# Stick-breaking attention and a PEER expert layer on one core: the sample triangles, the gate product and sixteen row blocks are moved

## The chip, the cores and the metric

The kernel runs on one core of a Trainium2 chip. The metric is the device time of one launch in microseconds (us); lower is better. TensorE multiplies, VectorE (DVE), ScalarE (ACT) and GpSimd (POOL) work elementwise, and SyncE (SP) issues most transfers, in the order of its program.

## The reference, cut to what matters

One step of a hybrid encoder for a prompt of 512 frames and 32 sample frames (544 columns), model width 2048, all in float32. The two parts that the change touches:

```python
def sb_block(q, k, v, q_pos, k_pos):          # 8 heads of 128
    z = einsum('bqhd,bkhd->bhqk', q, k) * (SB_HEAD_DIM ** -0.5)
    mask = (k_pos[None, :] < q_pos[:, None])[None, None]
    log_keep = where(mask, log_sigmoid(-z), 0.0)
    log_after = cumsum(log_keep, axis=3, reverse=True) - log_keep
    w = where(mask, exp(log_sigmoid(z) + log_after), 0.0)
    return einsum('bhqk,bkhd->bqhd', w, v)
...
    mixed = (sigmoid(gate_sb) * (o_sb @ w_branch_sb)
             + sigmoid(gate_rw) * (o_rw @ w_branch_rw))
...
def one_block(args):                          # PEER: 128 experts picked for each token, of 16384
    xb, ib, gb = args
    h = gelu(einsum('nkd,nd->nk', take(u_tab, ib, axis=0), xb))
    return einsum('nk,nkd->nd', gb * h, take(v_tab, ib, axis=0))
```

Between the attention and the experts lie an RWKV-7 branch, the merge, the output projection, norms and the top-k retrieval.

## The kernel before, in words

**Products.** A float32 product is made of three products of rounded parts: `W.hi` and `W.lo` are the high and low part of a weight unit (1 MB, 16 blocks of 128x128) that SP loads into `raw`, ACT rounds (line 150, or 164 by halves) and POOL subtracts (line 154, or 168). Two units are in flight. A unit over 544 columns is 96 matmuls.

**Attention** (`attention`, a loop over 8 heads). For each head TensorE projects q, k, v (`project(0..2)`, line 236), makes the scores z, and projects one unit of gates (`project(3)`), while ACT and DVE turn z into `SPL`, the log-keep terms (`sp_ready`). Then `tri` adds the triangle sums over `SPL` to the scores, in three banks: A (blocks 3 and 1), B (block 2 and the five sample blocks), C (block 0). ACT takes the exponential of each bank into `WT` (line 627), DVE masks the diagonal blocks (line 668), and TensorE makes the outputs (lines 576 to 580). The last bank's exponential and all masks come before the first output. ACT's sigmoid of the gates (line 618) and its rounding of the next weight unit stand between the log-keep terms and the exponentials.

**Rows.** The experts that one token group picks are later gathered by row from `u_d`, a copy of the table u with each 128x2048 block turned. `Rows` does a turn in three steps: SP loads 1 MB (line 204), DVE transposes it (line 210), SP stores it in four pieces of 256 KB (line 220). `store` waits on SP until that turn is done, so all that SP issues after it waits too. The 128 blocks are spread over stages: 64 in the attention (8 for each head), 32 in rwkv, 8 in the mix, 24 in the output projection.

**First expert stage** (`experts`, 22 groups, `first_groups` on SP). For a group, TensorE makes 16 products of 6 matmuls into four banks in turn, and DVE adds each to `H` (line 2214). A bank is free again when its add is done. At the start of group g, before the adds of g, DVE makes the coefficients of group g+1: `scale` (line 2197) needs the gates `Ge` and, by way of an ACT copy, the stored values `GE`. SP loads these: `kept(m)` is two loads into `GE`, `gates(m)` one load of 416 KB in short runs into `Ge`, then two weight units of group m. SP issues those of group g+2 while TensorE is on group g.

Of the kernel before, what the change touches and what calls it, by code (L numbers as in the profile page):

```python
# [14 lines left out]
P = 128  # L15
# [35 lines left out]

AT_ROWS, RW_ROWS, MX_ROWS, WO_ROWS = 64, 32, 8, 24
GBUF = 3
# [191 lines left out]
def build(nc, A, O):  # L245
    ctx = ExitStack()
    with ctx:
# [35 lines left out]
        with ExitStack() as back:  # L283
            sbk = lambda n, s, d=F32: back.enter_context(nc.sbuf_tensor(n, s, d))

            hh, hl = sbk("hh", [P, KB, T], F32R), sbk("hl", [P, KB, T], F32R)
            load_h = lambda a, b: h_d[a:b].rearrange("k p t -> p k t")
            rows = mix(nc, S, A, W.phase(base["mix"]), [A["w_out"][0], A["w_out"][1]], acc, psS, psR, hh, hl, gates_d, o_d, u_d, rows,
                       lambda pe: unit_product(pe, W.phase(base["out"]), 0, acc[0], hh, hl))
            with ExitStack() as ctx2:  # L290
                X = ctx2.enter_context(nc.sbuf_tensor("X2", [P, KB, T], F32))
                out_projection(nc, S, A, W.phase(base["out"]), [A["u"][0], A["u"][1]], acc, psS, hh, hl, X, u_d, rows)
                W2 = W.phase(base["n2"])

                def two_units(pe):
                    for c in range(2):
                        yield from dense_product(pe, W2, c, acc[c][:, 0, 0:TD], hh, hl)
                norm(nc, S, "n2", A, par, eps, psS, X, C_N2, hi=hh, lo=hl, keep=load_h, summed=True, W=W2, then=two_units,
                     following=[A["w_q"][0], A["w_q"][1]])
            IDX, GT = sbk("IDX", [P, P], U32), sbk("GT", [P, P])  # L300
            with ExitStack() as picks:
                IT = picks.enter_context(nc.sbuf_tensor("IT", [P, 3, TD], F32))
                iota = picks.enter_context(nc.sbuf_tensor("iota", [P, P], F32))
                retrieval(nc, S, A, W.phase(base["retrieval"]), [A["u"][TAIL], A["u"][TAIL + 1]], acc, psS, psR, hh, hl, IT, iota, IDX, GT, pre_d)
                gate_matrix(nc, S, A, W.phase(base["gates"]), [A["u"][PRE - 2], A["u"][PRE - 1]], acc, psS, psR, hh, hl, IT, iota, g_d, pre_d)
            H = sbk("H", [P, KB, T])
            experts(nc, S, A, W.phase(base["experts"]), accs, psS, psR, H, load_h, hh, hl, IDX, GT, g_d, pre_d, u_d)
            norm(nc, S, "nf", A, par, eps, psS, H, C_NF, out=O["yT"], summed=True)
# [138 lines left out]
def attention(nc, S, A, O, W, ahead, acc, psS, psR, xh, xl, gates_d, o_d, u_d):  # L447
# [3 lines left out]
    with ExitStack() as ctx:  # L451
# [5 lines left out]
        NA, SPL, WT = sb("NA", [P, ZN]), sb("SPL", [P, ZN]), sb("WT", [P, ZN])  # L457
        GB, OT = sb("GB", [P, T]), sb("OT", [P, T])
        UI, UO = sb("at_UI", [P, 2, D]), sb("at_UO", [P, 2, D])
        TURNS = AT_ROWS // HEADS  # L460
# [16 lines left out]

        UNITS = 4
        block = ctx.enter_context(nc.Block())

        @block.sync
        def _(sp):
# [13 lines left out]
            def head(i, last):  # L496
# [7 lines left out]
                for u in range(2):  # L504
                    W.load(sp, ahead[u] if last else row(A["w_in"], i + 1 + 8 * u), 4 + u, UNITS, i)
                    turned(i, last, (4 + 2 * u, 5 + 2 * u))
            with sp.Fori(0, HEADS - 1) as i:
# [11 lines left out]
        def _(pe):  # L519
            pe.sem_inc(S["at_o_ready"], 1)  # L520

            def head(i, first):
# [7 lines left out]
                if first:  # L530
                    pe.wait_ge(S["at_cst"], 64)
                    pe.wait_ge(S["pad_set"], 1)

# [19 lines left out]
                mm.then_inc(S["vt_ready"], 1)  # L553
                project(3)
                pe.wait_ge(S["vtm_evac"], 2 * i + 1)
# [11 lines left out]
                tri(lambda b: z_at(2, b * P), (2, 3), cols)  # L567
                for b in range(5):
                    mm = tri(lambda _: zbank["B"][:, 256 + 32 * b:288 + 32 * b], range(b, 5), smp)
                mm.then_inc(S["tri_ready"], 1)  # L570
                tri(lambda b: z_at(0, b * P), (0, 1, 2, 3), cols).then_inc(S["tri_ready"], 1)

                pe.wait_ge(S["vtm_evac"], 2 * i + 2)
                pe.wait_ge(S["wt_ready"], 4 * i + 4)
                for kb in range(4):
                    pe.matmul(psR[:, 1, kb * P:SEQ], VTM[:, kb, :], WT[:, cols(kb)], start=kb == 0, stop=kb == 3,
                              skip_group_check=True)
                for b in range(4):
                    pe.matmul(psS[:, 0, 0:DEC], CV[:, b, :], WT[:, smp(b)], start=b == 0, stop=False)
                pe.matmul(psS[:, 0, 0:DEC], VTM[0:DEC, 4, :], WT[0:DEC, smp(4)], start=False,  # L580
                          stop=True).then_inc(S["at_o_ready"], 1)
            head(0, True)
# [4 lines left out]
        def _(act):  # L587
# [3 lines left out]
            act.sem_inc(S["gate_stored"], 16)  # L591
            act.sem_inc(S["o_stored"], 16)

            with act.Fori(0, HEADS) as i:
# [13 lines left out]
                for n, b in enumerate("ABC"):  # L608
# [6 lines left out]

                W.wait_used(act, 3, UNITS, i)
                act.wait_ge(S["gate_stored"], 16 * i + 16)
                act.activation(GB[:, :].rearrange("p (h t) -> p h t", h=2), acc[1][:, :, 0:H2],
                               ACT.Sigmoid).then_inc(S["at_acc_free"], 1)
                act.wait_ge(S["at_acc_free"], UNITS * i + 6)  # L620
                act.dma_start(gates_d[bass.ds(i, 1)].rearrange("a p n -> (a p) n"), GB[:, :]).then_inc(S["gate_stored"], 16)
                W.split_hi(act, 5, UNITS, i)
                act.wait_ge(S["vt_ready"], 2 * i + 2)
                act.activation(VTM[0:DEC, 4, :], psR[0:DEC, 1, 0:P], ACT.Copy).then_inc(S["vtm_evac"], 1)
                for n, b in enumerate("ABC"):
                    act.wait_ge(S["tri_ready"], 3 * i + n + 1)
                    act.activation(WT[:, zcols[b]], zbank[b], ACT.Exp).then_inc(S["wt_exp"], 1)
                act.wait_ge(S["at_o_ready"], i + 2)
                act.wait_ge(S["o_stored"], 16 * i + 16)
# [11 lines left out]
        def _(dve):  # L641
            dve.memset(KT[:, T:SEQ + P], 0.0).then_inc(S["pad_set"], 1)
            R.start(dve)
            dve.wait_ge(S["at_cst"], 64)
            with dve.Fori(0, HEADS) as i:
# [12 lines left out]
                R.turn(dve, TURNS - 1, i)  # L658
                dve.wait_ge(S["wt_exp"], 3 * i + 3)
                n = 0  # L660
                for at, parts in ((ZCOL[3], 2 * P), (ZCOL[2], P), (ZCOL[0], P), (ZS + 128, DEC)):
                    s = slice(at, at + parts)
                    if parts == 2 * P:
                        out = WT[:, s].rearrange("p (a n) -> p a n", a=2)
                        m = before[:, :].unsqueeze(1).to_broadcast([P, 2, P])
                    else:
                        out, m = WT[:, s], before[:, 0:parts]
                    dve.scalar_tensor_tensor(out, out, 1.0, m, ALU.min, ALU.mult).then_inc(S["wt_ready"], 1)
# [744 lines left out]
def out_projection(nc, S, A, W, ahead, acc, psS, mh, ml, X, u_d, before):  # L1413

    with ExitStack() as ctx:
# [70 lines left out]
        def _(dve):  # L1486
# [4 lines left out]
            for q in range(4):  # L1491
                dve.wait_ge(S[f"n1loaded{q}"], 32)
                with dve.Fori(2 * q, 2 * q + 2) as i:
                    for u in range(N):
# [3 lines left out]
                        for c in range(1 + u):  # L1498
                            R.turn(dve, u + c, i)


def retrieval(nc, S, A, W, ahead, acc, psS, psR, hh, hl, IT, iota, IDX, GT, pre_d):
# [362 lines left out]

def experts(nc, S, A, W, accs, psS, psR, H, load_h, hh, hl, IDX, GT, g_d, pre_d, u_d):


    with ExitStack() as ctx:
# [21 lines left out]
        v_bank = lambda d, per: v_banks[d % 3] if per == N else accs[:, d % 4, 0:TD]  # L1891
        early = R[:, 2, 0:2 * TD].rearrange("p (k t) -> p k t", k=2)

        gathers, phases = [], []
# [18 lines left out]
        def _(sp):  # L1913
# [31 lines left out]

            def first_groups(i, last=False):
                if last:
# [3 lines left out]
                for h in range(2):  # L1951
                    v_unit(START + 2 + h, i, 2 * i + 1, h, 4)
                if not last:
                    kept(2 * i + 2)
                    gates(2 * i + 2, 0, 4 * i + 4)
                    for h in range(2):
                        v_unit(START + 4 + h, i, 2 * i + 2, h, 4)
                else:
                    gates(FIRST, 0, 2 * FIRST)
                    for h in range(2):  # L1960
                        W.load(sp, A["u"][PRE + h], C0 + h)
            with sp.Fori(0, FIRST // 2 - 1) as i:
                first_groups(i)
# [21 lines left out]
        def _(pool):  # L1985
# [18 lines left out]
            for c in range(2, C0 + 2):  # L2004
                for h in range(2):
                    lo(c, h)
                if c == 6:
                    pool.wait_ge(S["ex_early_kept"], 16 * START)
                    gather(GBUF)
            for j, (in_u, in_v, _) in enumerate(phases):  # L2010
# [172 lines left out]
        def _(dve):  # L2183
            dve.sem_inc(S["ex_coef"], 2)
            dve.sem_inc(S["ex_added"], 4)
            dve.sem_inc(S["gx_done"], GBUF)
            gates_stored(dve)
            dve.wait_ge(S["ex_ident"], 1)
# [52 lines left out]
            for g in range(FIRST):  # L2241
                if g + 1 < FIRST:
                    coefficients(g + 1)
                for h in range(2):
                    add(h, START + 2 * g + h, g, 4)

# [99 lines left out]
```

## Time and profile before

| what | us |
|---|---|
| median of 3 runs (4902.51 to 4907.39) | 4905.48 |
| the profiled execution | 4909.79 |
| its span, first to last instruction | 4907.8 |
| attention, first transfer to last output | 56 to 602 |
| first expert stage, first product to the last of 22 groups | about 2864 to 3300 |

In the rows of the timeline the first number is the start in us and the second the time; "[2.21 <-DVE WT L668]" is idle time before it and what ended it; x is how many instructions a row merges. A float32 matmul that isn't split shows as two records.

### The profile page before, as it was taken

The numbers are of one execution on the slowest core, as the hardware profiler recorded it, in microseconds if no ns is written. First come the engines' busy times: TensorE is split into PE (matmuls) and PEld (weight loads), VectorE is DVE, ScalarE is ACT, GpSimd is POOL, SyncE is SP. The second block draws the span as 40 slices with busy tenths as digits, with TensorE's granted clock in tenths as the row PEclk, the third lists the DMA queues.
The fourth block names the chain that finished last, engine by engine and source line by source line (L and its number), as shares of the span: only waits on it lengthen the run. The fifth ranks groups of instructions, "written<-read, shape, count | busy, mean of one in ns | idle before, by whom it ended". The sixth has DMA issues, their size and how long they took to land. (4 is left out here: it accounts for less than half of the span.)

```text
span 4907.8 us, 88494 instructions
## 1 busy us (share of the span) xinstructions
PE 4659.1 (95%) x34180; PEld 4466.3 (91%) x34180; DVE 2975.8 (61%) x4754; ACT 1393.5 (28%) x1798; POOL 2246.7 (46%) x865
## 2 busy tenths in 40 slices
PE   7999989999999898979999989999999999999997
PEld 6999888888888798979998989999999999999997
DVE  3333245555555432349977946656777777777777
ACT  3323322222222221222223333332233333223322
POOL 2222222222122132324443345556778877877876
PEclk8999999999999999989999999999999999999999
DMA  6999833333333477842333465547888888888884
GB/s 243 334 337 332 305 129 133 133 132 124 132 130 132 137 218 257 303 166 103 106 117 138 193 247 156 166 146 252 308 302 296 308 300 294 307 308 293 306 299 169
DMA packets 344264, 1078.81 MB, mean 220 GB/s; under 512 B 99457, under 2 KB 154113, under 8 KB 264961
## 3 DMA queue, kind: packets, MB, share of 16 engines
q1 hardware_dynamic: 292272, 784.66, 46.4%
q0 software_dynamic: 36864, 268.45, 14.6%
q10 hardware_dynamic: 14928, 22.84, 1.3%
q8 instruction: 150, 2.46, 0.2%
q14 instruction: 50, 0.40, 0.0%
HBM read 877.69 MB, written 198.14 MB: 219 GB/s over the span
## 5 line engine op out<-in xcount | busy, mean ns | idle before, releaser
L154 POOL TENSOR_TENSOR wlo<-raw,whi 128x2048 fp32r<-128x2048 f32 x174 | 802.0, 4610 | 2060.9 <-ACT whi L150 1762.2
L168 POOL TENSOR_TENSOR wlo<-raw,whi 128x1024 fp32r<-128x1024 f32 x424 | 1043.3, 2461 | 501.3 <-ACT whi L164 494.9
L164 ACT ACTIVATE whi<-raw 128x1024 fp32r<-128x1024 f32 x424 | 449.6, 1060 | 1012.1 <-PE psS L236 379.0
L236 PE MATMUL accs<-xh,whi 128*128 128x272 f32 x2624 | 579.0, 302 | 55.8 <-POOL wlo L154 26.4
L2232 DVE SCALAR_TENSOR_TENSOR Y<-R,HD,Y 128x2048 f32<-128x2048 f32 x127 | 440.2, 3466 | 234.4 <-DMA R<-in_v,IDX 229.6
L236 PE MATMUL accs<-xh,wlo 128*128 128x272 f32 x2624 | 548.0, 291 | 0.8 <-issue 0.8
L236 PE MATMUL accs<-xl,whi 128*128 128x272 f32 x2624 | 547.1, 290 | 0.0
L236 PE MATMUL accs<-hh,whi 128*128 128x272 f32 (+1 forms) x1696 | 466.7, 324 | 47.1 <-POOL wlo L154 23.0
L236 PEld LDWEIGHTS accs<-xh,whi 128*128 128x128 f32 x2624 | 416.1, 190 | 82.8 <-issue 37.0
L236 PE MATMUL psS<-hh,wlo 128*128 128x416 f32 x1344 | 475.4, 354 | 0.0
L236 PE MATMUL psS<-hh,whi 128*128 128x416 f32 x1344 | 472.1, 351 | 0.0
L236 PE MATMUL psS<-hl,whi 128*128 128x416 f32 x1344 | 470.1, 350 | 0.0
L236 PE MATMUL accs<-hh,wlo 128*128 128x272 f32 (+1 forms) x1696 | 452.9, 316 | 0.0
L236 PE MATMUL accs<-hl,whi 128*128 128x272 f32 (+1 forms) x1696 | 450.7, 315 | 0.0
L236 PEld LDWEIGHTS accs<-xh,wlo 128*128 128x128 f32 x2624 | 416.4, 191 | 1.2 <-issue 1.2
L236 PEld LDWEIGHTS accs<-xl,whi 128*128 128x128 f32 x2624 | 417.3, 191 | 0.0
L150 ACT ACTIVATE whi<-raw 128x2048 fp32r<-128x2048 f32 x174 | 332.4, 1911 | 144.0 <-DMA raw<-in_w_out 72.2
L236 PEld LDWEIGHTS accs<-hh,whi 128*128 128x128 f32 x1696 | 292.7, 191 | 58.6 <-POOL wlo L154 24.9
L236 PE MATMUL psR<-chi,whi 128*128 128x416 f32 x924 | 329.7, 357 | 0.1
L210 DVE STREAM_TRANSPOSE at_UO<-at_UI 128x2048 f32<-128x2048 f32 x64 | 147.6, 2309 | 295.3 <-DMA at_UI<-in_u 295.3
L236 PE MATMUL psR<-chi,wlo 128*128 128x416 f32 x924 | 325.9, 353 | 0.0
L236 PE MATMUL psR<-clo,whi 128*128 128x416 f32 x924 | 323.2, 350 | 0.0
(399 smaller groups left out, 9439.8 us busy)
## 6 DMA issues: line engine op xcount, KB each, us to landing
raw<-in_u SPq DMA_DIRECT2D x128, 1024.0 KB, 4.9
raw<-in_v SPq DMA_DIRECT2D x128, 1024.0 KB, 5.8
raw<-in_w_in SPq DMA_DIRECT2D x82, 1024.0 KB, 8.7
at_UI<-in_u SPq DMA_DIRECT2D x64, 1024.0 KB, 9.0
u_d<-at_UO SPq DMA_DIRECT2D x256, 256.0 KB, 6.2
g_d<-STG SPq DMA_DIRECT2D x8, 3328.0 KB, 10.3
Ge<-g_d SPq DMA_DIRECT2D x64, 416.0 KB, 10.8
wo_UI<-in_u SPq DMA_DIRECT2D x24, 1024.0 KB, 8.6
```

The source lines that it names most:

```text
L150: act.activation(self.hi[:, c % 2, :], self.raw[:, c % 2, :], ACT.Copy).then_inc(self.hi_done, 2)
L154: pool.tensor_tensor(self.lo[:, c % 2, :], self.raw[:, c % 2, :], self.hi[:, c % 2, :].bitcast(F32), ALU.subtract).then_inc(self.split_don ...
L164: act.activation(self.half(self.hi, c, h), self.half(self.raw, c, h), ACT.Copy).then_inc(self.hi_done, 1)
L168: pool.tensor_tensor(self.half(self.lo, c, h), self.half(self.raw, c, h), self.half(self.hi, c, h).bitcast(F32), ALU.subtract).then_inc(se ...
L210: dve.transpose(self.uo(b).rearrange("p (e k j) -> p e k j", e=4, j=32), self.ui(a).rearrange("p (k e j) -> p e k j", e=4, j=32)).then_inc ...
L236: mm = pe.matmul(out, w(k), x(k, n), start=a, stop=z)
L2232: dve.scalar_tensor_tensor(Y[:, :], r, HD[:, x:x + 1], Y[:, :], ALU.mult, ALU.add).then_inc(S["gx_done"], 1)
```

## The change

Attention: (1) the five sample triangles, before 15 products (30 records) of 32 columns, become one product of 160 columns with the triangle and four with the ones matrix, whose moving operand is a sample block repeated by a stride of zero. (2) `project(3)` stops after 13 of its 16 blocks; the last three follow the triangles. (3) The outputs start when bank A is masked, go in the order 3, 1, 2, samples, 0, and DVE masks each bank behind its exponential. (4) On ACT the sigmoid of the gates and the rounding behind it move behind the exponentials, and a one-column Exp ahead of them loads the table. (5) Six blocks of u are turned for each head, not eight. Experts: (6) the 16 blocks left over are turned in groups 0 to 15 of the first expert stage, through `R[:, 0]` and `R[:, 1]`: SP loads the first ahead of the loop; after the weight units of group g+1 it stores the block of group g and loads the next; DVE turns it between the two halves of the adds of group g. (7) GpSimd's first three gathers are issued 30 weight units later.

```diff
-AT_ROWS, RW_ROWS, MX_ROWS, WO_ROWS = 64, 32, 8, 24
+AT_ROWS, RW_ROWS, MX_ROWS, WO_ROWS, EX_ROWS = 48, 32, 8, 24, 16
...
-                    turned(i, last, (4 + 2 * u, 5 + 2 * u))
+                    turned(i, last, (4 + u,))
...
-                project(3)
+                pe.wait_ge(S["at_acc_free"], UNITS * i + 4)
+                gate = unit_product(pe, W, 3, acc[1], xh, xl, UNITS, i)
+                for _ in range(KB - BEHIND):
+                    next(gate)
...
-                for b in range(5):
-                    mm = tri(lambda _: zbank["B"][:, 256 + 32 * b:288 + 32 * b], range(b, 5), smp)
+                pe.matmul(zbank["B"][:, 256:416], cst["negtri"][:, :], SPL[:, ZS:ZS + 160], start=False, stop=False,
+                          skip_group_check=True)
+                for b in range(1, 5):
+                    mm = pe.matmul(zbank["B"][:, 256:256 + 32 * b].rearrange("p (c t) -> p c t", c=b), cst["negones"][:, :],
+                                   SPL[:, smp(b)].unsqueeze(1).to_broadcast([P, b, DEC]), start=False, stop=False,
+                                   skip_group_check=True)
                 mm.then_inc(S["tri_ready"], 1)
                 tri(lambda b: z_at(0, b * P), (0, 1, 2, 3), cols).then_inc(S["tri_ready"], 1)
-
+                for mm in gate:
+                    pass
+                mm.then_inc(W.used, 2)
...
                 pe.wait_ge(S["vtm_evac"], 2 * i + 2)
-                pe.wait_ge(S["wt_ready"], 4 * i + 4)
-                for kb in range(4):
...
+                pe.wait_ge(S["wt_ready"], 4 * i + 1)
+                for kb in (3, 1):
+                    outputs(kb)
+                pe.wait_ge(S["wt_ready"], 4 * i + 3)
+                outputs(2)
                 for b in range(4):
                     pe.matmul(psS[:, 0, 0:DEC], CV[:, b, :], WT[:, smp(b)], start=b == 0, stop=False)
...
+                pe.wait_ge(S["wt_ready"], 4 * i + 4)
+                outputs(0).then_inc(S["at_o_ready"], 1)
...
-                W.wait_used(act, 3, UNITS, i)
-                act.wait_ge(S["gate_stored"], 16 * i + 16)
-                act.activation(GB[:, :].rearrange("p (h t) -> p h t", h=2), acc[1][:, :, 0:H2],
-                               ACT.Sigmoid).then_inc(S["at_acc_free"], 1)
...
+                act.activation(warm[:, :], warm[:, :], ACT.Exp, scale=0.0).then_inc(S["at_warmed"], 1)
...
+                W.wait_used(act, 3, UNITS, i)
+                act.wait_ge(S["gate_stored"], 16 * i + 16)
+                act.activation(GB[:, :].rearrange("p (h t) -> p h t", h=2), acc[1][:, :, 0:H2],
+                               ACT.Sigmoid).then_inc(S["at_acc_free"], 1)
+                W.split_hi(act, 5, UNITS, i)
...
                 R.turn(dve, TURNS - 1, i)
-                dve.wait_ge(S["wt_exp"], 3 * i + 3)
...
+                for n, at, parts in ((1, ZCOL[3], 2 * P), (2, ZCOL[2], P), (2, ZS + 128, DEC), (3, ZCOL[0], P)):
+                    dve.wait_ge(S["wt_exp"], 3 * i + n)
...
+        RG = 2
+        ROWS = Rows(S, A, u_d, lambda b: R[:, 0, :], lambda b: R[:, 1, :], before, 1, RG, EX_ROWS // RG, 1, 1)
...
-            def first_groups(i, last=False):
+            def first_groups(i, last=False, turns=False, more=False):
...
                 for h in range(2):
                     v_unit(START + 2 + h, i, 2 * i + 1, h, 4)
+                if turns:
+                    ROWS.store(sp, 0, i)
+                    ROWS.load(sp, 1, i)
                 if not last:
                     kept(2 * i + 2)
                     gates(2 * i + 2, 0, 4 * i + 4)
                     for h in range(2):
                         v_unit(START + 4 + h, i, 2 * i + 2, h, 4)
+                    if turns:
+                        ROWS.store(sp, 1, i)
+                        if more:
+                            ROWS.load(sp, 2, i)
...
+            ROWS.load(sp, 0)
...
-                if c == 6:
+                if c == START + 4 * (EX_ROWS // RG) + 2:
                     pool.wait_ge(S["ex_early_kept"], 16 * START)
+                    ROWS.finish(pool)
                     gather(GBUF)
...
-                for h in range(2):
-                    add(h, START + 2 * g + h, g, 4)
+                add(0, START + 2 * g, g, 4)
+                if g < EX_ROWS:
+                    ROWS.turn(dve, g)
+                add(1, START + 2 * g + 1, g, 4)
```

## Rows read from the trace of the kernel before

**Rows 1.** The page: TensorE's busy time and instructions.
```profile
PE 4659.1 (95%) x34180; PEld 4466.3 (91%) x34180; DVE 2975.8 (61%) x4754; ACT 1393.5 (28%) x1798; POOL 2246.7 (46%) x865
```

**Rows 2.** Waits of TensorE: us in total, times, longest.
```profile
PE psR L576 <- DVE WT L668: 16.3, 8, 2.3
```

**Rows 3.** Timeline of TensorE, end of the fourth head to the next head.
```profile
320.29 0.31 PE L562 MATMUL psS<-SPL,at_negtri 128*128 128x32 f32 x2
...
323.56 1.10 PE L562 MATMUL psR<-SPL,at_negtri 128*128 128x512 f32 x2
...
324.50 1.46 PE L562 MATMUL psR<-SPL,at_negones 128*128 128x384 f32 x6
...
328.17 3.65 PE L576 MATMUL psR<-WT,VTM 128*128 128x512 f32 x8 [2.21 <-DVE WT L668]
...
333.31 0.52 PE L236 MATMUL accs<-xh,whi 128*128 128x272 f32 x2
```

**Rows 4.** Windows: length, busy us of each engine, PEclk (granted clock), DMA share, GB/s.
```profile
331.00:332.00 1.00, 1.00 (x6) 0.91 (x5) 0.00 (x0) 0.00 (x0) 0.00 (x0) 0.50 0.80 336
...
599.00:600.00 1.00, 1.00 (x6) 0.68 (x5) 0.00 (x0) 0.00 (x0) 0.00 (x0) 1.00 0.00 0
...
2864.00:2868.00 4.00, 4.00 (x12) 3.86 (x13) 0.00 (x0) 0.00 (x0) 0.00 (x0) 0.50 0.94 299
```

**Rows 5.** Timeline, last head: its first outputs and ACT's copy behind them.
```profile
597.91 1.42 PE L576 MATMUL psR<-WT,VTM 128*128 128x512 f32 x3 [1.74 <-DVE WT L668]
...
601.49 0.60 ACT L630 ACTIVATE OT<-psR 128x512 f32<-128x512 f32 x1 [4.69 <-PE psS L580]
```

**Rows 6.** Timeline of DVE and POOL, end of the fourth head.
```profile
314.17 1.00 DVE L656 TENSOR_TENSOR SPL<-SPL,at_before 128x128 f32<-128x128 f32 x5
...
322.73 4.51 POOL L154 TENSOR_TENSOR wlo<-raw,whi 128x2048 fp32r<-128x2048 f32 x1 [13.10 <-ACT whi L150]
```

**Rows 7.** First expert stage: timeline of DVE and SP, and a wait (2900 to 3200).
```profile
3007.42 1.10 DVE L2197 TENSOR_TENSOR psS<-psS,Ge 128x416 f32<-128x416 f32 x2 [0.98 <-ACT psS L2115]
...
3009.61 2.76 DVE L2214 TENSOR_TENSOR H<-accs,H 128x416 f32<-128x416 f32 x5
...
3015.11 0.59 DVE L2214 TENSOR_TENSOR H<-accs,H 128x416 f32<-128x416 f32 x1 [0.54 <-PE accs L236]
...
3025.75 1.10 DVE L2197 TENSOR_TENSOR psS<-psS,Ge 128x416 f32<-128x416 f32 x2 [0.98 <-ACT psS L2115]
...
3010.21 0.94 SPq L1933 DMA_DIRECT2D GE<-pre_d  x2
3011.40 0.40 SPq L1928 DMA_DIRECT2D Ge<-g_d  x1
...
PEld accs L236 <- DVE H L2214: 4.0, 16, 0.3
```

**Rows 8.** DMA issues, 2900 to 3250: count, size, median us to landing.
```profile
Ge<-g_d SPq DMA_DIRECT2D x19, 416.0 KB, 6.6
```

**Rows 9.** Timeline of SP and DVE, fifth head: a store, a load, its turn.
```profile
334.60 3.87 SPq L220 DMA_DIRECT2D u_d<-at_UO  x4
338.67 0.68 SPq L204 DMA_DIRECT2D at_UI<-in_u  x1
...
346.68 2.31 DVE L210 STREAM_TRANSPOSE at_UO<-at_UI 128x2048 f32<-128x2048 f32 x1 [11.99 <-DMA at_UI<-in_u]
```

**Rows 10.** Timeline of SP and DVE in the mix: store, gates, their first use.
```profile
1689.02 2.11 SPq L220 DMA_DIRECT2D u_d<-OF  x4
...
1691.81 0.93 SPq L1327 DMA_DIRECT2D G<-gates_d  x2
...
1698.43 0.72 DVE L1401 TENSOR_TENSOR G<-psS,G 128x544 f32<-128x544 f32 x1 [0.24 <-DMA G<-gates_d]
```

**Rows 11.** Timeline of TensorE and DVE, start of the first expert stage.
```profile
2863.76 0.69 PE L236 MATMUL psR<-hh,whi 128*128 128x416 f32 x1 [7.34 <-PEq L1759]
...
2895.62 1.10 DVE L2197 TENSOR_TENSOR psS<-psS,Ge 128x416 f32<-128x416 f32 x2 [11.68 <-DMA Ge<-g_d]
```

More of the change, by code:

```diff
@@ L291, in build @@
                 X = ctx2.enter_context(nc.sbuf_tensor("X2", [P, KB, T], F32))
-                out_projection(nc, S, A, W.phase(base["out"]), [A["u"][0], A["u"][1]], acc, psS, hh, hl, X, u_d, rows)
+                rows = out_projection(nc, S, A, W.phase(base["out"]), [A["u"][0], A["u"][1]], acc, psS, hh, hl, X, u_d, rows)
                 W2 = W.phase(base["n2"])
@@ L306, in build @@
             H = sbk("H", [P, KB, T])
-            experts(nc, S, A, W.phase(base["experts"]), accs, psS, psR, H, load_h, hh, hl, IDX, GT, g_d, pre_d, u_d)
+            experts(nc, S, A, W.phase(base["experts"]), accs, psS, psR, H, load_h, hh, hl, IDX, GT, g_d, pre_d, u_d, rows)
             norm(nc, S, "nf", A, par, eps, psS, H, C_NF, out=O["yT"], summed=True)
@@ L458, in attention @@
         GB, OT = sb("GB", [P, T]), sb("OT", [P, T])
+        warm = sb("at_warm", [P, 1])
         UI, UO = sb("at_UI", [P, 2, D]), sb("at_UO", [P, 2, D])
@@ L476, in smp @@
             return slice(ZS + 32 * b, ZS + 32 * b + 32)
-        UNITS = 4
+        UNITS, BEHIND = 4, 3
         block = ctx.enter_context(nc.Block())
@@ L531, in head @@
                     pe.wait_ge(S["at_cst"], 64)
-                    pe.wait_ge(S["pad_set"], 1)
+                    pe.wait_ge(S["pad_set"], 2)
                 pe.wait_ge(S["at_acc_free"], UNITS * i + 4)
@@ L567, in head, with outputs @@
                 tri(lambda b: z_at(2, b * P), (2, 3), cols)
-                for b in range(5):
-                    mm = tri(lambda _: zbank["B"][:, 256 + 32 * b:288 + 32 * b], range(b, 5), smp)
+                pe.matmul(zbank["B"][:, 256:416], cst["negtri"][:, :], SPL[:, ZS:ZS + 160], start=False, stop=False,
[4 more added lines that the diff above has]
+                                   skip_group_check=True)
                 mm.then_inc(S["tri_ready"], 1)
                 tri(lambda b: z_at(0, b * P), (0, 1, 2, 3), cols).then_inc(S["tri_ready"], 1)
-                pe.wait_ge(S["vtm_evac"], 2 * i + 2)
-                pe.wait_ge(S["wt_ready"], 4 * i + 4)
-                for kb in range(4):
-                    pe.matmul(psR[:, 1, kb * P:SEQ], VTM[:, kb, :], WT[:, cols(kb)], start=kb == 0, stop=kb == 3,
-                              skip_group_check=True)
+                for mm in gate:
+                    pass
+                mm.then_inc(W.used, 2)
+                def outputs(kb):
+                    return pe.matmul(psR[:, 1, kb * P:SEQ], VTM[:, kb, :], WT[:, cols(kb)], start=kb == 3, stop=kb == 0,
+                                     skip_group_check=True)
+                pe.wait_ge(S["vtm_evac"], 2 * i + 2)
+                pe.wait_ge(S["wt_ready"], 4 * i + 1)
[3 more added lines that the diff above has]
+                outputs(2)
                 for b in range(4):
                     pe.matmul(psS[:, 0, 0:DEC], CV[:, b, :], WT[:, smp(b)], start=b == 0, stop=False)
-                pe.matmul(psS[:, 0, 0:DEC], VTM[0:DEC, 4, :], WT[0:DEC, smp(4)], start=False,
-                          stop=True).then_inc(S["at_o_ready"], 1)
+                pe.matmul(psS[:, 0, 0:DEC], VTM[0:DEC, 4, :], WT[0:DEC, smp(4)], start=False, stop=True)
+                pe.wait_ge(S["wt_ready"], 4 * i + 4)
+                outputs(0).then_inc(S["at_o_ready"], 1)
             head(0, True)
@@ L592, in _ @@
             act.sem_inc(S["o_stored"], 16)
+            act.wait_ge(S["pad_set"], 2)
             with act.Fori(0, HEADS) as i:
@@ L614, in _ @@
                 act.activation(NA[:, :], NA[:, :], ACT.Ln, bias=1.0).then_inc(S["act_sp"], 1)
-                W.wait_used(act, 3, UNITS, i)
-                act.wait_ge(S["gate_stored"], 16 * i + 16)
-                act.activation(GB[:, :].rearrange("p (h t) -> p h t", h=2), acc[1][:, :, 0:H2],
-                               ACT.Sigmoid).then_inc(S["at_acc_free"], 1)
-                act.wait_ge(S["at_acc_free"], UNITS * i + 6)
-                act.dma_start(gates_d[bass.ds(i, 1)].rearrange("a p n -> (a p) n"), GB[:, :]).then_inc(S["gate_stored"], 16)
-                W.split_hi(act, 5, UNITS, i)
+                act.activation(warm[:, :], warm[:, :], ACT.Exp, scale=0.0).then_inc(S["at_warmed"], 1)
+                act.wait_ge(S["at_warmed"], i + 1)
                 act.wait_ge(S["vt_ready"], 2 * i + 2)
@@ L627, in _ @@
                     act.activation(WT[:, zcols[b]], zbank[b], ACT.Exp).then_inc(S["wt_exp"], 1)
+                W.wait_used(act, 3, UNITS, i)
[3 more added lines that the diff above has]
+                W.split_hi(act, 5, UNITS, i)
+                act.wait_ge(S["at_acc_free"], UNITS * i + 6)
+                act.dma_start(gates_d[bass.ds(i, 1)].rearrange("a p n -> (a p) n"), GB[:, :]).then_inc(S["gate_stored"], 16)
                 act.wait_ge(S["at_o_ready"], i + 2)
@@ L642, in _ @@
             dve.memset(KT[:, T:SEQ + P], 0.0).then_inc(S["pad_set"], 1)
+            dve.memset(warm[:, :], 0.0).then_inc(S["pad_set"], 1)
             R.start(dve)
@@ L658, in _ @@
                 R.turn(dve, TURNS - 1, i)
-                dve.wait_ge(S["wt_exp"], 3 * i + 3)
-                n = 0
-                for at, parts in ((ZCOL[3], 2 * P), (ZCOL[2], P), (ZCOL[0], P), (ZS + 128, DEC)):
+                for n, at, parts in ((1, ZCOL[3], 2 * P), (2, ZCOL[2], P), (2, ZS + 128, DEC), (3, ZCOL[0], P)):
+                    dve.wait_ge(S["wt_exp"], 3 * i + n)
                     s = slice(at, at + parts)
@@ L1499, in _ @@
                             R.turn(dve, u + c, i)
+    return R.after
 def retrieval(nc, S, A, W, ahead, acc, psS, psR, hh, hl, IT, iota, IDX, GT, pre_d):
@@ L1863, in _, with experts @@
                 token_block(i, 1)
-def experts(nc, S, A, W, accs, psS, psR, H, load_h, hh, hl, IDX, GT, g_d, pre_d, u_d):
+def experts(nc, S, A, W, accs, psS, psR, H, load_h, hh, hl, IDX, GT, g_d, pre_d, u_d, before):
     with ExitStack() as ctx:
@@ L1961, in first_groups @@
                         W.load(sp, A["u"][PRE + h], C0 + h)
-            with sp.Fori(0, FIRST // 2 - 1) as i:
+            ROWS.load(sp, 0)
+            with sp.Fori(0, EX_ROWS // RG - 1) as i:
+                first_groups(i, turns=True, more=True)
+            first_groups(EX_ROWS // RG - 1, turns=True)
+            with sp.Fori(EX_ROWS // RG, FIRST // 2 - 1) as i:
                 first_groups(i)
@@ L2186, in _ @@
             dve.sem_inc(S["gx_done"], GBUF)
+            ROWS.start(dve)
             gates_stored(dve)
```

## The prediction

> **What bounds the kernel now.** I read the page first: TensorE is busy 95% of the span [rows 1]. A gain must therefore shorten TensorE's own list or take away one of its waits, and anything that makes TensorE wait costs in full. Next came the waits of TensorE in the attention: one repeats in every head, the first output waiting for the last mask, 16.3 us over 8 heads [rows 2]. Then the timeline of one head's end [rows 3], with the granted clock [rows 4], and last, for the moved turns, the timeline of SP and DVE in the first expert stage [rows 7]. There TensorE has no idle time of note, but it waits 16 times for up to 0.3 us for the add behind the coefficients: the four banks are used up to the last. A coefficient that comes 1 us late costs TensorE 1 us.
>
> **The attention.** The terms for one head:
>
> The sample triangle: 30 records between 320.29 and 323.56 [rows 3], 0.109 us each, 3.27 us. After, there are 5 products, 10 records. None has more than 160 columns, and records of 32 columns set the 0.109; at that step they are 1.1 us, with the wider one 1.15. Saved: 2.1 us. Whether a repeated operand is read as fast no row shows; bounds are 1.1 us and the 3.27 of today, and I take 1.15, since every short record here costs one step.
>
> The wait for the masks: bank C's triangle ends near 325.96, outputs start at 328.17. In its place come three gate blocks, 3/16 of a unit. A unit is 96 matmuls at 0.125 us, 12.0 us, so they are 2.3 us of work that only moves. Bank C's exponential (0.60) and mask (0.3) take 0.9 us with their hand-overs about 1.2, inside the 2.3, and output 0 now comes last. Saved: 2.0 us, the mean of rows 2. The sigmoid, its table load and the rounding behind it no longer stand ahead of the exponentials.
>
> The clock: behind the wait TensorE runs at half its clock, 1.2 GHz [rows 4]. The outputs then take 328.17 to 333.3, 5.2 us; in the last head, at full clock, 597.91 to 601.49, 3.6 us [rows 5]. That last head and one other have their slow stretch in bank C's triangle instead, so each head loses about 1.6 us once. With neither the wait nor the long run of 32-column records I expect the stretches to go. If they stay, 1.6 us less for each head.
>
> What could eat this: the triangles now start 2.3 us earlier, at 315.7 in this head; the log-keep terms end at 315.17 [rows 6]. That fits with 0.5 us to spare, and DVE has fewer turns ahead of them. The next weight unit's low part ends at 327.2 [rows 6] and will end about 7 us later against the head; its product begins one unit (12 us) into the next head, so it is hidden. Sum: 5.7 us x 8 = 46 us gained; 4.1 x 8 = 33 if the clock stays.
>
> Two turns fewer for each head take 2 MB in and 2 MB out of a busy DMA; TensorE waited for none of it there, so this itself gives 0.
>
> **The experts.** A turn costs DVE 2.31 us [rows 9]. DVE sits idle 0.54 us before each add [rows 7], and four banks give 4.5 us; alone the turn is hidden. The SP queue is another matter. SP issues loads for group g+2 while group g runs. Before: gates issued at 3011.40, used at 3025.75, which leaves 14.3 us for a landing of 6.6 [rows 7, 8]. After, `store` of group g stands ahead of `kept(g+2)` and `gates(g+2)`, and waits for the turn in the middle of group g. Queued behind that wait are four stores, the load of the next block, two `GE` loads and the gates, and DVE's coefficients wait for the gates; behind those stand the adds, and TensorE's banks.
>
> The time of one group is then a loop: coefficients 3007.42 to 3009.61, 2.2 us; eight adds to 3015.70, 6.1; turn 2.3; then from SP's first store to the gates' landing. Before, a group is 3025.75 - 3007.42 = 18.33 us. The last term is what no row shows. Low end, by issue alone: stores 2.1 [rows 10], load 0.7 [rows 9], two `GE` loads up to the gates 1.2 [rows 7], landing 6.6 [rows 8]: 10.6 us. The bytes speak for more: 1.0 MB of stores, 1.0 MB of load and 0.4 MB for `GE` go ahead of 0.4 MB gates, 2.9 MB. In the attention a load behind one store landed 346.68 - 334.60 = 12.1 us after the store's issue [rows 9], with 0.8 MB of other tiles moving. In the mix, a store and load of half the size and two gates (1.6 MB) took 1698.3 - 1689.0 = 9.3 us [rows 10]; in proportion 2.9 MB would be 16.8, the high end. I take 13, next to the attention's 12.1, whose bytes are nearest.
>
> Group time: 2.2 + 6.1 + 2.3 + 13 = 23.6 us, 5.3 more than before. TensorE then stands still for 5 us in each group. Behind a pause of 7.3 us at the head of this stage [rows 11] it ran at 1.2 GHz for 4 us [rows 4], and behind 2.2 us in a head too, where that cost the 1.6 us above; I take the same 1.6 here, and it falls into the adds ahead of the turn. So 6.9 us for each group. The stores of turns 0 to 15 delay gates 2 to 17: 16 x 6.9 = 110 us. Low: 10.6 gives 21.2 us for a group, and with no clock loss 2.9 x 16 = 46. High: 16.8 gives 9.1 + 1.6 = 10.7, x 16 = 171.
>
> The weight units come behind the gates as well, but are needed more than half a group later. The first load also stands ahead of gates(1), for which DVE already waits 11.68 us at the stage's start [rows 11]: 3 us more (1 MB at the 336 GB/s of rows 4), 0 to 6. The gathers start later, but still ahead of their first use, near ten units on; `finish` holds up POOL only behind turn 15: 0.
>
> By "Queues, rings and completion order" in the page "DMA: Bandwidth & Descriptors" of the Trainium skill, each DMA engine takes descriptors in ring order; by that the gates wait for the 2 MB ahead, as I have it. If they could overtake, the landing of rows 8 would hold, a group would lose 2.9 us, and the sum would be 4905.5 - 46 + 46 + 3 = 4908.5. Rows 9 speak for the rule: the load behind a store landed 8.0 us after its own issue.
>
> **Sum.** 4905.5 - 46 + 110 + 3 = 4972.5 us. The terms come from the profiled execution (4909.8, of which 2.0 lie outside the span of 4907.8), which stood 4.3 over the median; against it the sum is 4977.
>
> **The rivals.**
> The gates land by issue alone. The loss is 46 + 0 to 3, the gain 33 to 46: 4905 to 4922, no change or barely slower. For it: DMA engines are half idle in this stage. Against: rows 9 and 10. Chance 0.13, of which 0.05 is within 0.2%.
> The row work is hidden and the attention decides: faster. Coefficients stay in time if the gates land within 7.7 us of the turn's end (3025.75 less 3018.0); then 4905.5 - 46 = 4860. The kernel is faster as long as the landing term stays under about 10 us. Against: even the issue-only sum is 10.6. For: issue was quick where the queue was empty, and a shorter landing than the median is possible. Chance 0.12.
> The attention's gain doesn't come (the sample operand is slow, or the log-keep terms become the wait, from 0.5 us lateness on): 4905.5 + 110 + 3 = 5018. Chance 0.07.
> Two weight units and stores crowd the gates (16.8): 4905.5 - 46 + 171 + 3 = 5033. Chance 0.08.
> The forecast itself: 0.60.
>
> **Chances and range.** A change under 0.2% (10 us) can't be told from none. Slower: 0.60 + 0.07 + 0.08 and 0.08 of the first rival, 0.83. Same: 0.05. Faster: 0.12. The range runs from the issue-only case to the crowded one, 4900 to 5035; the forecast's own is 4940 to 5005. Predicted: 4973.
>
> **What the profile of the changed kernel would show.** In the attention: 10 records of the sample triangle in about 1.2 us, no wait on the masks, a head of some 61.5 us where it was 67.2, full clock through the head's end. In the expert stage: groups 1 to 16 some 25 us apart at the first `scale`, "DMA Ge<-g_d" as what ends DVE's idle time, TensorE idle some 5 us in each, half clock behind it, and groups 18 on at 18.3 again. SP's gates issued after the stores. If `scale` still comes each 18.3 us, I am wrong about the queue and the kernel is faster.

## The result, and the profile after

The changed kernel takes 4985.59 us (median of 4 runs, 4982.52 to 4986.62) against 4906.43 for the kernel before: 1.0157 times as long, 95% interval 1.0142 to 1.0172, or 79 us more. The prediction was 4973 (4900 to 5035), slower.

Two stages moved. The last head's output is copied out at 551.8 us, where it was 601.5 [rows 5]: 49.7 us gained, 46 forecast. The first dot product behind the first expert stage comes at 3410.1 us and came at 3333.0, so 77.1 later; with the 49.3 by which that stage starts earlier, it has grown by 126.4 us, and 113 were forecast (16 x 6.9 + 3).

The end of a head, on TensorE (timeline of the changed kernel; compare [rows 3]):

```profile
298.63 0.44 PE L572 MATMUL psS<-SPL,at_negtri 128*128 128x160 f32 x2
298.90 1.05 PE L575 MATMUL psS<-SPL,at_negones 128*128 128x32 f32 x8
299.80 1.02 PE L566 MATMUL psR<-SPL,at_negtri 128*128 128x512 f32 x2
300.66 1.46 PE L566 MATMUL psR<-SPL,at_negones 128*128 128x384 f32 x6
301.87 0.50 PE L236 MATMUL accs<-xh,whi 128*128 128x272 f32 x2
...
304.21 1.46 PE L585 MATMUL psR<-WT,VTM 128*128 128x128 f32 x6
...
307.31 0.81 PE L236 MATMUL accs<-xh,whi 128*128 128x272 f32 x2
```

The sample triangle runs from 298.63 to 299.80, 1.17 us in place of 3.27: the eight records with an operand repeated by a stride of zero take 0.90 us from start to start, 0.11 each, as the plain short records did (0.109). The gate blocks follow bank C without a gap, the outputs follow them, and these take 3.1 us, at full clock (a granted clock of 1.00 in the window 130 to 540 us, where the kernel before had 0.97 from 130 to 590).

The first expert stage, SP's queue (timeline of the changed kernel):

```profile
2941.43 2.92 SPq L220 DMA_DIRECT2D u_d<-R  x4
2944.54 1.05 SPq L204 DMA_DIRECT2D R<-in_u  x1
2946.25 1.11 SPq L1957 DMA_DIRECT2D GE<-pre_d  x2
2947.73 1.02 SPq L1952 DMA_DIRECT2D Ge<-g_d  x1
```

and DVE there (the same timeline; compare [rows 7]):

```profile
2929.58 1.10 DVE L2234 TENSOR_TENSOR psS<-psS,Ge 128x416 f32<-128x416 f32 x2 [7.00 <-DMA Ge<-g_d]
...
2931.77 2.07 DVE L2251 TENSOR_TENSOR H<-accs,H 128x416 f32<-128x416 f32 x4
...
2939.10 2.30 DVE L210 STREAM_TRANSPOSE R<-R 128x2048 f32<-128x2048 f32 x1
...
2955.00 1.10 DVE L2234 TENSOR_TENSOR psS<-psS,Ge 128x416 f32<-128x416 f32 x2 [6.76 <-DMA Ge<-g_d]
```

Read as a loop: coefficients 2.2 us, eight adds 7.3 (2931.77 to the turn), turn 2.3, and 13.6 from SP's first store at 2941.43, which comes at once when the turn ends, to the next `scale` at 2955.00. Of these 13.6, 6.3 pass until the gates are issued (2947.73) and 7.3 from there to `scale`. That is 25.4 us in all; the next two groups take 26.3 and 26.8. A group was 18.33 us. What ended DVE's idle time before `scale` was ACT, 0.98 us; now it is the DMA of `Ge`, 7 us. Waits of the same stage (2900 to 3250: us in total, times, longest in us):

```profile
DVE psS L2234 <- DMA Ge<-g_d: 95.6, 14, 7.0
PEld accs L236 <- DVE H L2251: 85.4, 14, 6.3
```

and one window of it, before and after the change (its length in us, then PE, PEld, DVE, ACT and POOL busy, the mean granted clock, the DMA share, GB/s):

```profile
3000.00:3100.00 100.00, 100.00 (x526) 97.73 (x525) 60.86 (x108) 33.80 (x45) 52.11 (x23) 1.00 0.52 158
...
3000.00:3100.00 100.00, 76.93 (x356) 74.10 (x355) 49.03 (x79) 24.13 (x31) 35.20 (x15) 0.88 0.60 191
```

TensorE is busy 77% of a stretch in which it had been busy throughout, at a mean granted clock of 0.88. Behind the waits of 6 us it runs at 1.2 GHz for a while: in windows of 1 us the granted clock is 0.50 from 2929 to 2935 us in the group shown, full by 2936, and 0.50 from 2905 to 2911 in the group before it. Meanwhile the DMA engines are only 60% busy. The stage waits for the order on the queue, not for bandwidth; `order` below shows it.

### The profile page after: what moved, and what is told of

Its sections match the earlier page's. It is cut to its first block and busy times, and to the rows that moved or that the text cites. A ratio compares the mean times of both kernels' runs of the same rounds, so it can differ in the third digit from the quotient of the medians.

```text
span 4984.1 us, 88189 instructions
## 1 busy us (share of the span) xinstructions
PE 4660.1 (93%) x34020; PEld 4472.0 (90%) x34020; DVE 2965.4 (59%) x4755; ACT 1396.8 (28%) x1805; POOL 2246.5 (45%) x865
## 5 line engine op out<-in xcount | busy, mean ns | idle before, releaser
L236 PE MATMUL accs<-chi,whi 128*128 128x416 f32 x704 | 265.7, 377 | 101.3 <-DVE H L2251 101.1
```

Source lines behind the costliest of these rows:

```text
L236: mm = pe.matmul(out, w(k), x(k, n), start=a, stop=z)
```

## The experiments

My theory had two independent parts: TensorE's own list in the attention, and in the expert stage gates that queue behind a store that waits. The rival for the loss was the turn itself: its DVE time, or its bytes, wherever SP issues them.

A difference of some us between two totals can come from code that both kernels share: from the last output of the attention to the first `scale` of the expert stage the code is the same in all thirteen traces, and it took 2264.8 to 2278.7 us. So the two stages are also read by themselves. From the traces, in us: when the last head's output is copied out, and the time from the first `scale` to the first dot product behind the 22 groups.

| kernel | attention's end | expert stage |
|---|---|---|
| before | 601.5 | 454.8 |
| changed | 551.8 | 581.0 |
| attn_only | 560.9 | 455.4 |
| turns_only | 601.2 | 581.4 |
| order | 551.7 | 458.4 |
| order_first_load | 553.4 | 453.9 |
| load_behind | 554.5 | 524.7 |
| again8 | 558.2 | 518.9 |
| again16small | 563.9 | 473.5 |
| order_gate_ahead | 550.7 | 457.7 |
| outputs_wait_all | 552.1 | 459.0 |
| outputs_wait_all_gate_ahead | 559.7 | 457.2 |
| order_old_triangle | 575.1 | 456.4 |

**attn_only.** The attention's changes alone.

```diff
-AT_ROWS, RW_ROWS, MX_ROWS, WO_ROWS, EX_ROWS = 48, 32, 8, 24, 16
+AT_ROWS, RW_ROWS, MX_ROWS, WO_ROWS, EX_ROWS = 64, 32, 8, 24, 0
-                    turned(i, last, (4 + u,))
+                    turned(i, last, (4 + 2 * u, 5 + 2 * u))
```

> The attention's new order alone: 8 blocks of u turned for each head as before, none in the expert stage. My theory has the whole loss in the expert stage and the attention's gain in TensorE's own list: the traces put the end of the attention 49.7 us earlier, so 4906 - 50 = 4856 us, whatever the number of turns for each head. The rival, that part of the gain comes from the DMA that two turns fewer for each head set free, would leave this kernel short of it: 4875 or more.

Measured: 4862.89 us, ratio 0.9916 (0.9891 to 0.9941). The attention ends at 560.9, 9.1 us later than with six turns. That was neither of the two figures: most of the gain is TensorE's own, but not all. It is more than the spread: the four kernels with this attention and six turns a head end it at 551.7 to 554.5, the three with eight at 558.2 to 563.9. TensorE's waits for the log-keep terms in attn_only (the same query for the changed kernel has only one such wait, of 7.0 us, in the first head, where the longest one here is too):

```profile
PE psS L566 <- DVE SPL L677: 14.4, 5, 9.4
```

and one head in which it waits, DVE and TensorE (timeline):

```profile
482.73 2.31 DVE L210 STREAM_TRANSPOSE at_UO<-at_UI 128x2048 f32<-128x2048 f32 x1 [7.01 <-DMA at_UI<-in_u]
484.97 1.15 DVE L672 SCALAR_TENSOR_TENSOR SPL<-psS,NA 128x512 f32<-128x512 f32 x2
...
487.81 1.14 PE L566 MATMUL psS<-SPL,at_negtri 128*128 128x128 f32 x4 [1.73 <-DVE SPL L677]
```

The heads are shorter, the DMA engines are busy 100% of the time (window 130 to 540 us; 87% in the changed kernel), and the seventh turn, which waits for its load, holds up the log-keep terms. The waits beyond the changed kernel's 7.0 us are 7.4 us of the 9.1.

**turns_only.** The moved turns alone, with the attention's old body at six turns a head.

```diff
     def attention(...):        # as before the change
-                    turned(i, last, (4 + 2 * u, 5 + 2 * u))
+                    turned(i, last, (4 + u,))
```

> The moved turns alone: 6 for each head, 16 in the expert stage, the attention's products, waits and ACT's order as before. If the two parts are independent, as my theory has it, 4906 + 126 = 5032 us (the traces: the first expert stage is 126.5 us longer). If six turns a head help the attention by themselves, it is below 5025.

Measured: 5030.97 us, ratio 1.0256 (1.0230 to 1.0282), 127 us over its own kernel before. Its attention still ends at 601.2: six turns help only a head that has become short.

**order.** One thing moved on SP.

```diff
                 kept(2 * i + 2)
                 gates(2 * i + 2, 0, 4 * i + 4)
+                if turns:
+                    ROWS.store(sp, 0, i)
+                    ROWS.load(sp, 1, i)
                 for h in range(2):
                     v_unit(START + 4 + h, i, 2 * i + 2, h, 4)
-                if turns: ...        # the odd blocks too: now behind the gates that followed them
```

> The changed kernel with one thing moved on SP: store and load of a block stand behind the next group's GE and gate loads, not ahead of them. Same turns on DVE, same bytes, same stage. My theory (the gates queue behind a store that waits for the turn, then behind its bytes) gives the whole 126 us back but the first load's share: 4856 to 4868 us. The rival, that the turn's own DVE time or the bytes added to the stage cost TensorE its banks wherever they stand, leaves it near 4985, or above 4920 if half of it holds.

Measured: 4855.15 us, ratio 0.9908 (0.9880 to 0.9935). The same turns and bytes in the same groups cost next to nothing: the stage takes 458.4 us, 3.0 more than without any turn (attn_only), and order_first_load below takes 2.5 of them back. Its SP and DVE (timeline):

```profile
2919.71 0.95 SPq L1957 DMA_DIRECT2D GE<-pre_d  x2
2920.90 0.44 SPq L1952 DMA_DIRECT2D Ge<-g_d  x1
2927.56 2.92 SPq L220 DMA_DIRECT2D u_d<-R  x4
...
2916.90 1.10 DVE L2235 TENSOR_TENSOR psS<-psS,Ge 128x416 f32<-128x416 f32 x2 [0.98 <-ACT psS L2152]
...
2925.08 2.30 DVE L210 STREAM_TRANSPOSE R<-R 128x2048 f32<-128x2048 f32 x1
...
2935.21 1.10 DVE L2235 TENSOR_TENSOR psS<-psS,Ge 128x416 f32<-128x416 f32 x2 [0.98 <-ACT psS L2152]
```

The gates are issued at 2920.90 and needed at 2935.21, 14.3 us, as before the change. A group is 18.3 us again, with DMA engines 89% busy (window 3000 to 3100 us). The weight units stand behind the store, as in the changed kernel; ACT waits for them up to 4.8 us, and TensorE is busy throughout all the same. The rival is gone. So is any cost of the gathers issued later: from the first dot product to the end it is 1573.5 us here and 1575.1 in attn_only, where they are issued early.

**again16small.** Waiting and issuing against bytes. 64 blocks are turned in the attention, the last 16 again in the expert stage, and there the transfers are small.

```diff
+        before = (before[0] - EX_ROWS,) + tuple(before[1:])
+        ROWS.part = 2        # of 16 column blocks, in each store and each load after the first
```

> What of the loss is waiting and issuing, and what is bytes. 64 blocks are turned in the attention and the 16 of the expert stage are turned there a second time (same values), in the changed kernel's place on SP, but each load after the first and each store moves an eighth of the bytes (0.13 MB and 4 x 0.03 MB), so the waits, the five issues and DVE's turn stay. My theory: the term from the first store to the gates' landing falls from 13.6 us to the issue sum of about 10, a group from 26.4 to 22 or 23 us, so 4856 + 16 x (3.7 to 4.7) = 4915 to 4931 us. If bytes don't matter, near 4985. If only bytes matter and the wait doesn't, near 4860.

Measured: 4882.29 us, ratio 0.9954 (0.9937 to 0.9970), 19 us over attn_only, so 1.2 us a group (18.1 us in the stage, 1.1 a group); I had expected 3.7 to 4.7.

```profile
2957.89 1.91 SPq L222 DMA_DIRECT2D u_d<-R  x4
...
2962.15 0.38 SPq L1956 DMA_DIRECT2D Ge<-g_d  x1
...
2967.00 1.10 DVE L2238 TENSOR_TENSOR psS<-psS,Ge 128x416 f32<-128x416 f32 x2 [2.29 <-DMA Ge<-g_d]
```

First store to `scale` is 9.1 us (8.3 to 9.1 over the groups), not 10.6. The gates are used 4.9 us behind their issue. For the 6.6 of [rows 8], which I had summed, a weight unit is issued some 2 us ahead of the gates (3009.55 against 3011.40); that it makes the difference is likely, not shown. So the wait and these small transfers leave the gates about 1 us late. The other 4.5 us of the 13.6 come with the size of the transfers, and not only as time in the DMA engines: 2.0 of them are SP's issuing, 6.3 us from the first store to the gates against 4.3 here, and 2.4 are the landing, 7.3 against 4.9.

**load_behind.** The changed kernel with only the block's load moved behind the gates; the store stays ahead.

```diff
                 if turns:
                     ROWS.store(sp, 0, i)
-                    ROWS.load(sp, 1, i)
                 if not last:
                     kept(2 * i + 2)
                     gates(2 * i + 2, 0, 4 * i + 4)
+                    if turns:
+                        ROWS.load(sp, 1, i)
```

> The changed kernel with only the block's load moved behind the next gates; the store, and its wait for the turn, stay ahead of them. Splits the bytes: store and wait against load. Ring order gives the load's 1.0 MB back to the gates: the term from first store to landing falls from 13.6 us to about 9.5, a group from 26.4 to 21.5 us or so with less time at half clock, so 4863 + 16 x 3.2 = about 4905 us (4890 to 4930). If the store's bytes are what holds the gates, it stays over 4950.

Measured: 4920.42 us, ratio 1.0029 (1.0020 to 1.0039).

```profile
2974.14 2.92 SPq L220 DMA_DIRECT2D u_d<-R  x4
...
2979.73 0.38 SPq L1952 DMA_DIRECT2D Ge<-g_d  x1
...
2985.00 1.10 DVE L2235 TENSOR_TENSOR psS<-psS,Ge 128x416 f32<-128x416 f32 x2 [4.04 <-DMA Ge<-g_d]
```

10.9 us from the first store to `scale` in this group, 10.4 to 11.4 over all, with 5.3 of it behind the gates' issue. The load's place in the queue is worth 65 us of the totals (4985.6 - 4920.4) and 56 of the stage (581.0 - 524.7): some 3 us a group directly, and less time at half clock behind shorter waits, which the adds ahead of the turn show: 6.0 to 8.8 us, five groups at 6.0, where the changed kernel has 7.3 to 8.8.

**again8.** Eight turns in the stage, full size, in the changed kernel's SP order, the last 8 blocks a second time.

```diff
-AT_ROWS, RW_ROWS, MX_ROWS, WO_ROWS, EX_ROWS = 48, 32, 8, 24, 16
+AT_ROWS, RW_ROWS, MX_ROWS, WO_ROWS, EX_ROWS = 64, 32, 8, 24, 8
-                    turned(i, last, (4 + u,))
+                    turned(i, last, (4 + 2 * u, 5 + 2 * u))
+        before = (before[0] - EX_ROWS,) + tuple(before[1:])
```

> The changed kernel's SP order with 8 turns in the expert stage (the last 8 blocks a second time, same values; 64 blocks turned in the attention). If each turn costs its own group the same, as my theory of the loop has it, this stands 8 x 7.9 = 63 us over the kernel with none (4863): 4926 us. If the loss builds up over the stage, or most of it is a cost of the stage's start, it is off that line: over 4945 or under 4905.

Measured: 4925.00 us, ratio 1.0039 (1.0025 to 1.0053). That is 62 us over attn_only, 7.8 for each turn; by the stage's length it is 63.5 us, 7.9 for each turn, against 125.6 us and 7.9 with sixteen. Each turn costs its own group, and nothing builds up.

**order_first_load.** On `order`, the stage's first load behind the loads for group 1.

```diff
-            ROWS.load(sp, 0)
-            first_groups(0, turns=True)
+            first_groups(0, turns=True, first=True)    # loads block 0 behind gates(1)
```

> On the kernel with the moved SP order (4855): the stage's first load of a block stands behind the loads for group 1 and not ahead of them. My prediction charged 3 us (0 to 6) to that place: 4852 us, and TensorE's one long wait at the stage's start falls from 11.7 to about 9.5 us, as before the change. If nothing is won, the gates of group 1 wait for something else.

Measured: 4854.16 us, ratio 0.9899 (0.9883 to 0.9916); the total can't tell 1 us. The trace can: DVE's wait for the gates of group 1, in `order`:

```profile
2841.49 1.10 DVE L2235 TENSOR_TENSOR psS<-psS,Ge 128x416 f32<-128x416 f32 x2 [13.92 <-DMA Ge<-g_d]
```

and in this kernel:

```profile
2843.87 1.10 DVE L2236 TENSOR_TENSOR psS<-psS,Ge 128x416 f32<-128x416 f32 x2 [11.44 <-DMA Ge<-g_d]
```

2.5 us, against 3 in the sum.

**order_gate_ahead.** On `order`, all gate blocks ahead of the triangles.

```diff
-        UNITS, BEHIND = 4, 3
+        UNITS, BEHIND = 4, 0
```

(with the release of the weight unit moved up beside it)

> On the kernel with the moved SP order (4855): all 16 gate blocks stand ahead of the triangles again; the outputs' order, ACT's order and the triangle stay as changed. My prediction gave the wait for the masks (2.0 us a head) to the three blocks behind the triangles. If that is right, this kernel waits again: 4855 + 8 x 2 = 4871 us, and more if the clock falls behind the wait. The rival: the new order of the outputs alone hides the masks, since outputs 3, 1, 2 and the samples need 2.3 us and the last bank's exponential and mask 1.2; then 4855, within 5.

Measured: 4854.92 us, ratio 0.9900 (0.9884 to 0.9917), the same as `order`. With the outputs in their new order, the three blocks behind the triangles are worth nothing; TensorE never waits for a mask.

**outputs_wait_all** and **outputs_wait_all_gate_ahead.** The outputs wait for all masks, once with the three blocks behind the triangles, once without.

```diff
-                pe.wait_ge(S["wt_ready"], 4 * i + 1)
+                pe.wait_ge(S["wt_ready"], 4 * i + 4)
```

(and no wait further down)

> On the kernel with the moved SP order (4855): the outputs wait for all masks again, then go 3, 1, 2, 0, samples; the three gate blocks stay behind the triangles. Either of the two covers the masks by itself, is now my reading: the three blocks need 2.3 us, exponential and mask of the last bank 1.2. So 4855, within 5. If it is 4865 or more, the blocks don't cover them and the order of the outputs is what does.

> As the last, with all gate blocks ahead of the triangles as well, so that nothing covers the masks: TensorE waits 1.3 us a head (ACT is free already, so less than the 2.0 of before), 4855 + 8 x 1.3 = 4865 us with the clock at 2.4 GHz; 4878 if the slow stretch (1.6 us a head) comes back with the wait. If it stays at 4855, the wait of before came from ACT's order and neither the blocks nor the order of the outputs matter.

Measured: 4859.14 us, ratio 0.9910 (0.9893 to 0.9926), and 4871.96 us, ratio 0.9926 (0.9909 to 0.9942). Without either cover the wait is back, 1.1 us a head, 8.8 in all (waits of TensorE):

```profile
PE psR L583 <- DVE WT L684: 8.8, 8, 1.1
```

It was 16.3 us [rows 2]. For the other half what is left of the change is ACT's order (the sigmoid with its table load, and the rounding, behind the exponentials) and DVE's masking bank by bank; no run puts either back, so this is by elimination and not shown. Neither kernel is told from `order` by its interval; the traces tell the second. Its span is 16.6 us over `order` (4870.3 - 4853.7), and 8.0 of them are in the attention (559.7 against 551.7), which fits the wait; 8.6 lie in the part between the two stages, whose code is the same.

**order_old_triangle.** On `order`, the 15 products of 32 columns again.

> On the kernel with the moved SP order (4855): the five sample triangles in 15 products of 32 columns again. My theory: 2.1 us a head, 8 x 2.1 = 17, so 4872 us, if the clock stays at 2.4 GHz; 4885 if the run of short records alone brings the slow stretch back, as it did in two of the heads before (1.6 us each, 8 heads).

Measured: 4879.60 us, ratio 0.9959 (0.9943 to 0.9974), 24 us over `order`; the attention ends 23.4 us later. The products account for 17 of them (2.1 a head, from the rows). In the trace 3 heads, not 8, have a stretch at half clock (windows of 1 us, 120 to 123, 185 to 188 and 250 to 253), an estimated 5 us more at 1.6 each.

## Why the prediction was right, and where it was not

**The queue.** Right, step by step: `store` ahead of the gates on SP, the wait for the turn, the gates behind, TensorE's four banks used up. `order` shows it by undoing just that, with the same transfers and the same turns: 130 us less in total, of which 122.6 in the stage (581.0 against 458.4) and 7.1 in the part between the stages, whose code is the same. The landing term was 13.6 us for 13 taken. That it came so near has luck in it: I took it next to a pair of transfers in the attention (12.1), and no row showed that it would hold here.

**The low end of that term**, 10.6 us, came out nearly right from two wrong parts. Its issue was 4.0 us and is 6.3: the 2.1 for the stores came from the mix, whose stores are half the size [rows 10], and full ones take 2.9; the load takes 1.05 for 0.7, and there are gaps between them. Its landing was 6.6 us and is 4.9 where little is queued (again16small). At full size issue alone thus gives about 6.3 + 4.9 = 11.2 us (an estimate), and the rival of a faster kernel, which needed a term under about 10, was no nearer than I wrote. With small transfers (9.1) it does come true, 4882.

**Two terms of a group** were too small. The landing was 0.6 us longer than taken. And I charged 1.6 us for the half clock; the adds ahead of the turn took 7.3 to 8.8 us, 8.2 on average, which is 2.1 over the 6.1 of [rows 7]. The fifteen groups whose successor's gates stand behind a store and a load take 26.3 us on average, 8.0 over 18.33, where I had 6.9; behind the last store there is no load, and that group takes 23.6. The first of the sixteen took 20.3 in the kernel before, so together they lose 123 us for the 110 forecast. That is the 13 us by which the sum fell short on this stage; the first load cost 2.5 for 3.

**The ring order.** The rule of the Trainium skill that I weighed (page "DMA: Bandwidth & Descriptors", "Queues, rings and completion order") is that each DMA engine takes the descriptors of a ring in order. The runs agree with it: from their issue to their use the gates took 4.9 us behind an eighth of the bytes, 5.3 behind the full store and 7.3 behind store and load, so they did not overtake the load. They don't tell it from a mere sharing of the engines, which would make the gates late as well. And the store's 1 MB added only 0.4 us there: issued 5.6 us earlier, it seems to have been nearly through, so "the 2 MB ahead" was in effect the load.

**The triangle.** 1.17 us for 1.15, so 17 us; the 24 of `order_old_triangle` fit that, with the clock's share.

**The wait for the masks.** The size was right, the cause not. I let the three gate blocks replace all 2.0 us. In fact 1.1 us of it is covered by the order of the outputs or by the blocks, either of which is enough, so that the blocks can go back without loss. The other half is, by elimination, the work of ACT's and DVE's new order.

**The clock in the attention.** Right: the stretch at each head's end is gone. The missing wait alone does not bring that, since the old triangle has a slow stretch in 3 heads without it (`order_old_triangle`). With the short triangle a wait of 1.1 us brought none back (`outputs_wait_all_gate_ahead`); the short triangle with the whole wait of before was not run. The attention gained 49.7 us for 46 forecast; kernels with the same attention differ by nearly 3.

**Two turns fewer a head** I set at 0, since TensorE waited for no transfer there. With the old heads this is so (601.2 against 601.5). With the short ones it is worth 8 to 9 us (4862.9 against 4855.2, 560.9 against 551.8): eight turns then make the log-keep terms late, the very wait that I named as a rival but tied to another cause. That is why the two halves, -41 and +127 by themselves, give +79 and not +86. The 0 was right only for the old attention.

The best kernel here is `order` (4855, or 4854 with the first load moved): 1% under the kernel before, with all that the change does and its turns in the groups where the change puts them.

## What to carry to other kernels

When work is put into an in-order queue, look not at what it costs but at what stands behind it, and by when that is needed: a store that waits for a result made in the middle of a step belongs behind all loads that the next step's start needs. Price the issuing from rows with transfers of the same size, and the landing by what is still under way ahead of it, not by a median landing time taken where other transfers stood ahead. And when a stage gets shorter, work that hid in it beside the critical path may become the next wait.

## What was not expected of the hardware

A matmul's moving operand repeated by a stride of zero costs no more than a plain one (8 records in 0.90 us, start to start). Four stores of 256 KB, with nothing else of SP's just ahead of them, are issued in 2.9 us, where stores of an eighth of the size take 1.9. A wait of 1.1 us in each head (outputs_wait_all_gate_ahead, granted clock 1.00 from 130 to 540 us) or of up to 1.6 in each group (again16small) was not followed by a stretch at 1.2 GHz, while the 2.2 us of before, in most heads, and the 6 us of the changed kernel were. The wait alone doesn't decide it: in load_behind one of 2.6 us (2966.45) was followed by none.
